# Low operands stored beside the high ones, and one 512-column product for both, in three down projections

### What does this kernel compute?

```python
def sq_relu_mlp(h, w1, w2):                      # first block, width 4096
    return jnp.square(jax.nn.relu(h @ w1)) @ w2
...
# layer 0: on x and on ctx (512 tokens); layer 1: on x alone (256 tokens)
x = x + gm * sq_relu_mlp(modulate(rms_norm(x, g_mlp[l]), sm, cm), w_mlp1[l], w_mlp2[l])
...
def conv_ffn(x, w_up, conv_w, conv_b, w_down):   # second block, two layers, width 3072
    h = causal_dwconv(x @ w_up, conv_w, conv_b)
    u, g = jnp.split(h, 2, axis=-1)
    return (u * jax.nn.gelu(g)) @ w_down
...
h = h + conv_ffn(rms_norm_2(h, ffn_norm_g[l]), ffn_w_up[l], ffn_conv_w[l], ffn_conv_b[l], ffn_w_down[l])
```

### Which lines change?

The low activations of these three down projections are written into the unused half of `g_hi` (columns 256 to 511, called `g2_lo`), beside the high ones. Where the new `wide_products` is used, the high weights then meet both in one matmul of 512 columns, and the low weights meet the high half in one of 256: two matmuls in place of three. The product with the low half lands in columns 256 to 511 of the PSUM bank, so the read-out adds two halves to `x`: the upper half first, a join with its own end, then the lower half as before. The last chunk of FFN 0 and the last chunk of FFN 1 keep three matmuls, as do the MLP of layer 0 and the up projections.

```diff
+        g2_lo = g_hi[:, :, SEQ:ALLT]
...
-                        PT(g_lo[:, 2 * j:2 * j + 2, 0:SEQ], ffn_p[:, :, :], g_hi[:, 2 * j:2 * j + 2, 0:SEQ].bitcast(F32),
+                        PT(g2_lo[:, 2 * j:2 * j + 2, :], ffn_p[:, :, :], g_hi[:, 2 * j:2 * j + 2, 0:SEQ].bitcast(F32),
                            ALU.subtract).then_inc(g_ready, 2)
...
+            def wide_products(o, wh, wl, both, k):
+
+                if k < KT - 1:
+                    mm(o, wh, both, start=(k == 0), stop=False)
+                    return mm(o[:, 0:SEQ], wl, both[:, 0:SEQ], start=False, stop=False)
+                mm(o[:, 0:SEQ], wl, both[:, 0:SEQ], start=False, stop=False)
+                return mm(o, wh, both, start=False, stop=True)
...
                     for m in range(2):
+                        wh, wl = w_hi[:, s, k, m * P:(m + 1) * P], w_lo[:, s, k, m * P:(m + 1) * P]
+                        if lo is None:
+                            last = wide_products(ps[:, bank + m, :], wh, wl, hi[:, k, :], k)
+                            continue
                         o = ps[:, bank + m, 0:cols.stop - cols.start]
...
-                            gemm_f_pair(n, g_hi, g_lo, width, (g_ready, G0[f"mlp{l}"], 8, it), at)
+                            gemm_f_pair(n, g_hi, None if l else g_lo, width, (g_ready, G0[f"mlp{l}"], 8, it), at)
...
-                            gemm_f(n, g_hi, g_lo, width, None, at)
+                            gemm_f(n, g_hi, None if l else g_lo, width, None, at)
...
-                            gemm_f_pair(n, g_hi, g_lo, slice(0, SEQ), (g_ready, G0[f"ffn{l}"] + 8 * third))
+                            gemm_f_pair(n, g_hi, None, slice(0, SEQ), (g_ready, G0[f"ffn{l}"] + 8 * third))
...
-                            gemm_f(n, g_hi, g_lo, slice(0, SEQ), None)
+                            gemm_f(n, g_hi, g2_lo if third == 2 and c == 11 else None, slice(0, SEQ), None)
...
+                if wide:
+                    for m in ms:
+                        t = tile0 + m
+                        last = STT(x[:, t, 0:SEQ], ps[:, bank + m, SEQ:ALLT], ada[:, l, part + t, 0:1], x[:, t, 0:SEQ],
+                                   ALU.mult, ALU.add)
+                    own.step(last)
+                    own.join()
...
+                if wide:
+                    own.step(TT(x[:, t, 0:SEQ], ps[:, b:b + 2, SEQ:ALLT], x[:, t, 0:SEQ], ALU.add))
+                    own.join()
                 TT(x[:, t, 0:SEQ], ps[:, b:b + 2, 0:SEQ], x[:, t, 0:SEQ], ALU.add).then_inc(psum_free, freed)
...
-                                gated(n, 2 * (c - 4), l, 40, at)
+                                gated(n, 2 * (c - 4), l, 40, at, wide=l == 1)
...
-                        added(n, 2 * (c - 8))
+                        added(n, 2 * (c - 8), wide=not (ends and c == 11))
```

More of the change, by code:

```diff
@@ L582, in gemm_f @@
                     for m in range(2):
+                        wh, wl = w_hi[:, s, k, m * P:(m + 1) * P], w_lo[:, s, k, m * P:(m + 1) * P]
+                        if lo is None:
+                            last = wide_products(ps[:, bank + m, :], wh, wl, hi[:, k, :], k)
+                            continue
                         o = ps[:, bank + m, 0:cols.stop - cols.start]
-                        wh, wl = w_hi[:, s, k, m * P:(m + 1) * P], w_lo[:, s, k, m * P:(m + 1) * P]
                         mm(o, wh, hi[:, k, cols], start=(k == 0), stop=False)
@@ L620, in part @@
                         for m in range(2):
+                            wh, wl = w_hi[:, s, k, m * P:(m + 1) * P], w_lo[:, s, k, m * P:(m + 1) * P]
+                            if lo is None:
+                                last = wide_products(ps[:, 2 * s + m, :], wh, wl, hi[:, k, :], k)
+                                continue
                             o = ps[:, 2 * s + m, 0:cols.stop - cols.start]
-                            wh, wl = w_hi[:, s, k, m * P:(m + 1) * P], w_lo[:, s, k, m * P:(m + 1) * P]
                             mm(o, wh, hi[:, k, cols], start=(k == 0), stop=False)
@@ L1258, in last_chunk @@
                         mm(o, wh, g_hi[:, k, 0:SEQ], start=(k == 0), stop=False)
-                        mm(o, wh, g_lo[:, k, 0:SEQ], start=False, stop=False)
+                        mm(o, wh, g2_lo[:, k, 0:SEQ], start=False, stop=False)
                         last = mm(o, wl, g_hi[:, k, 0:SEQ], start=False, stop=(k == KT - 1))
@@ L2075, in attention, with gated @@
                     out_lo(q0 + q)
-            def gated(n, tile0, l, part, at=same, bank=None, halves=None, ms=(0, 1)):
+            def gated(n, tile0, l, part, at=same, bank=None, halves=None, ms=(0, 1), wide=False):
                 if halves is None:
@@ L2093, in gated, with added @@
                     last.then_inc(psum_free, 1)
-            def added(n, tile0, at=same, freed=1, bank=None):
+            def added(n, tile0, at=same, freed=1, bank=None, wide=False):
                 dve.wait_ge(gemm_done, at(n + 1))
@@ L2327, in quarter @@
                         if early:
-                            gated(n, 2 * (c - 4), l, 40, at)
+                            gated(n, 2 * (c - 4), l, 40, at, wide=True)
                         if not ends:
@@ L2340, in quarter @@
                             dve.wait_ge(ghi_ready, up)
-                            TT(g_lo[:, 2 * c:2 * c + 2, 0:w], relu2[:, :, 0:w], g_hi[:, 2 * c:2 * c + 2, 0:w].bitcast(F32),
+                            TT(g2_lo[:, 2 * c:2 * c + 2, :] if l else g_lo[:, 2 * c:2 * c + 2, 0:w], relu2[:, :, 0:w], g_hi[:, 2 * c:2 * c + 2, 0:w].bitcast(F32),
                                ALU.subtract).then_inc(g_ready, 2)
@@ L2373, in _ @@
                 with dve.Fori(0, 3) as it:
+                    if l:
+                        own.enter(it, 4)
                     quarter(it, 0)
+                if l:
+                    own.leave(3)
                 quarter(None, 3)
@@ L2582, in ffn @@
                             dve.wait_ge(prod_hi, pair0 + 4)
-                            TT(g_lo[:, 6:8, 0:SEQ], ffn_p[:, :, :], g_hi[:, 6:8, 0:SEQ].bitcast(F32), ALU.subtract)\
+                            TT(g2_lo[:, 6:8, :], ffn_p[:, :, :], g_hi[:, 6:8, 0:SEQ].bitcast(F32), ALU.subtract)\
                                 .then_inc(g_ready, 2)
```

### What did one profiled run look like?

One profiled execution on the slowest core, in us unless ns is written; L12 is line 12 of the kernel. 1 busy time (PEld: TensorE's weight loads), 2 busy tenths in 40 slices (PEclk: granted clock), 3 DMA queues, 4 the chain that ended last, 5 costly groups with the idle time before them and its releaser, 6 DMA issues.

```text
span 1570.7 us, 27286 instructions
## 1 busy us (share of the span) xinstructions
PE 1541.4 (98%) x11058; PEld 1391.0 (89%) x11058; DVE 1126.6 (72%) x1740; ACT 744.2 (47%) x1064; POOL 162.8 (10%) x153
## 2 busy tenths in 40 slices
PE   9999999999999999989999999999999999999998
PEld 6786777788888888968999999999999999999998
DVE  5676669666666766867666578668786889887786
ACT  4215534222232323365444465666464667665554
POOL 0341000000000000410000010201020111021110
PEclk9999999999999999999999999999999999999999
DMA  9861243433443352425554542335555444545551
GB/s 390 326 247 56 107 161 115 154 121 130 167 143 134 134 208 68 167 85 184 188 186 162 188 163 105 135 135 179 177 183 186 162 171 179 188 162 208 179 180 52
DMA packets 36525, 257.76 MB, mean 164 GB/s; under 512 B 4087, under 2 KB 4088, under 8 KB 5968
## 3 DMA queue, kind: packets, MB, share of 16 engines
q1 hardware_dynamic: 29952, 211.85, 37.4%
q0 software_dynamic: 6480, 44.58, 7.6%
HBM read 255.37 MB, written 1.05 MB: 163 GB/s over the span
## 4 chain that ended last, share of the span: by engine, by line
PE 86%; DVE 7%; ACT 4%; issue 2%; DMA 1%; SPq 0%; DVEq 0%; ACTq 0%
PE ps L585 17%; PE ps L586 17%; PE ps L587 17%; PE ps L623 4%; PE ps L624 4%; PE ps L625 4%; PE ps L711 1%; PE ps L602 1%; PE ps L695 1%; PE ps L604 1%; PE ps L603 1%; PE ps L696 1%; PE ps L697 1%; DVE w_lo L1874 1%; ACT w_hi L1361 1%
## 5 line engine op out<-in xcount | busy, mean ns | idle before, releaser
L1361 ACT ACTIVATE w_hi<-w_raw 128x1024 fp32r<-128x1024 f32 x378 | 395.7, 1056 | 524.0 <-PE ps L587 293.0
L1874 DVE TENSOR_TENSOR w_lo<-w_raw,w_hi 128x1024 fp32r<-128x1024 f32 x375 | 468.2, 1253 | 139.1 <-ACT w_hi L1361 135.6
L585 PE MATMUL ps<-h_hi,w_hi 128*128 128x256 f32 (+1 forms) x1616 | 495.7, 307 | 1.8 <-DVE h_lo L1927 1.3
L587 PE MATMUL ps<-h_hi,w_lo 128*128 128x256 f32 (+1 forms) x1616 | 493.0, 305 | 0.0
L586 PE MATMUL ps<-h_lo,w_hi 128*128 128x256 f32 (+1 forms) x1616 | 493.0, 305 | 0.0
L585 PEld LDWEIGHTS ps<-h_hi,w_hi 128*128 128x128 f32 x1616 | 308.7, 191 | 19.9 <-issue 3.8
L587 PEld LDWEIGHTS ps<-h_hi,w_lo 128*128 128x128 f32 x1616 | 308.7, 191 | 13.1
L586 PEld LDWEIGHTS ps<-h_lo,w_hi 128*128 128x128 f32 x1616 | 308.8, 191 | 12.8
L623 PE MATMUL ps<-g_hi,w_hi 128*128 128x256 f32 (+1 forms) x448 | 140.8, 314 | 0.0
L625 PE MATMUL ps<-g_hi,w_lo 128*128 128x256 f32 (+1 forms) x448 | 140.4, 313 | 0.0
L624 PE MATMUL ps<-g_lo,w_hi 128*128 128x256 f32 (+1 forms) x448 | 140.4, 313 | 0.0
(11 more groups left out here) (377 smaller groups left out, 2471.8 us busy)
## 6 DMA issues: line engine op xcount, KB each, us to landing
w_raw<-in_w_stream SPq DMA_DIRECT2D x188, 1024.0 KB, 4.8
ada_r<-in_w_ada POOLq DMA_DIRECT2D x28, 1024.0 KB, 5.1
ada_g<-in_w_ada POOLq DMA_DIRECT2D x12, 1024.0 KB, 6.8
ada_r<-in_w_ada SPq DMA_DIRECT2D x4, 1024.0 KB, 14.7
ada_g<-in_w_ada SPq DMA_DIRECT2D x4, 1024.0 KB, 23.1
x<-in_x_in SPq DMA_DIRECT2D x2, 1024.0 KB, 6.4
w_raw<-in_w_stream SPq DMA_DIRECT2D x4, 512.0 KB, 18.9
p_inv<-in_pool_inv POOLq DMA_DIRECT2D x2, 512.0 KB, 7.3
```

The lines of the kernel that those rows point to most:

```text
L585: mm(o, wh, hi[:, k, cols], start=(k == 0), stop=False)
L587: last = mm(o, wl, hi[:, k, cols], start=False, stop=(k == KT - 1))
L1361: A(w_hi[:, n % 2, k, :].rearrange("p k n -> p (k n)"), w_raw[:, n % 4, k.start * CH:k.stop * CH], ACT.Copy)\
L1874: TT(w_lo[:, n % 2, k, :].rearrange("p k n -> p (k n)"), w_raw[:, n % 4, k.start * CH:k.stop * CH], w_hi[:, n % 2, k, :].rearrange("p k n ...
```

### How fast was the old version?

| what | before |
|---|---|
| median of three runs | 1575.19 us |
| the profiled execution's own time | 1572.52 us |
| its span, first instruction to last | 1570.7 us |
| mean granted TensorE clock, as a share of 2.4 GHz | 0.997 |
| TensorE matmuls, busy share of the span | 98% (11058 of them) |
| VectorE / ScalarE / GpSimd, busy share | 72% / 47% / 10% |
| chain that ended last: TensorE / VectorE / ScalarE | 86% / 7% / 4% |

### What was expected?

TensorE, busy for 98% of the span, was taken as the bound. Saving 7.9 us, less waits of 3.1 + 2.4 (pairs) and 1.3 + 1.4 + 0.55 (ends), gave +0.85 us on 1575.19: 1576.0 us, range 1571.3 to 1579.5.

### What happened to the run time?

Run time stayed within half a per cent, up by 0.41%.

The change takes 1577.89 us in the median (20 runs), the kernel before, on the same chips, 1571.89 (20 runs): the ratio is **1.0041, with an interval of 1.0032 to 1.0050**, some 6.4 us slower. The time lies in the forecast range, but by luck: the three runs of before that the forecast started from were 3.3 us above the median of the twenty. The difference was missed. +0.85 us was forecast, with a range that is -3.9 to +4.3 us as a difference; measured are 6.0 by the medians, about twice the 3.15 us that the forecast calls the least that can be told from no change.

The account below looks back on a forecast made before the run.

Parts of the forecast that it names:

- Both streams at a single width keep the fixed part, so I take 0.347: Down projections: a wide plus a narrow product take 0.347 us against 0.360 for three narrow, saving 7.9 us in all.
- the fixed part: The 0.013 us of each TensorE product that does not depend on its columns, at both widths.
- rival 3: Wide chunks: alternating widths cost what three narrow products cost, only the waits remain, 1583.9 us; chance 0.07.
- a sign of being wrong: Wide chunks taking over 5.6 us instead of 5.55, which would point to rival 3 or Rival 4.
- The bounds: For a wide and a narrow product together: 0.360 us, nothing saved, and 0.320 us, 24 us saved.
- Rival 4: Product stream: the fixed part is really small, all but 2.5 ns stays with a wide product, 1582.4 us; chance 0.04.
- The pairs: The chunk behind each pair waits for the doubled read-out: 3.1 us in MLP 1, 2.4 us in the FFNs.
- The ends: Longer read-outs delay TensorE by 1.3 us behind MLP 1, 1.4 behind FFN 0, 0.55 at FFN 1's last chunk.
- rivals 1 and 2: First: only the pairs wait, 1572.8 us, chance 0.18. Second: the read-outs stay hidden, full saving, 1567.3 us, chance 0.09.
- The pauses of about 1 us should leave the clock alone: TensorE's new waits would not lower its granted clock, so no cost was put on it.

Follow-up runs that it names:

- a1: Changed kernel with the wide product taken apart into two of 256 columns, layout and doubled read-outs kept: 1581.22 us, ratio 1.0057.
- a2: Changed kernel with the widths grouped in each tile, both wide products next to each other and both narrow ones: 1574.23 us, ratio 1.0022.
- b1: Changed kernel with the edits of a2, a3 and a4 together: 1565.71 us, ratio 0.9958 to the kernel before.
- a4: Changed kernel with the last quarter of MLP 1 and last third of each FFN back at three narrow products and one read-out: 1572.12 us, ratio 0.9994.
- a3: Changed kernel with the chunk behind each pair put into free banks 6 and 7, so it waits for no read-out: 1574.21 us, ratio 1.0012.
- c2: Kernel before, with VectorE delayed by unneeded instructions ahead of the last sums of squares of MLP 1 and FFN 0: 1578.13 us, ratio 1.0034.
- c1: Changed kernel with TensorE's waits behind MLP 1 and FFN 0 filled with 7 and 10 products that nobody reads: 1576.18 us, ratio 1.0026.

### Why was the prediction right or wrong, step by step?

1. **"Both streams at a single width keep the fixed part, so I take 0.347": the step that failed.** A stream that alternates costs 0.351 to 0.3535 for wide and narrow, 0.3525 in the mean: beyond the 0.351 from which rival 3 decides, and 5.64 us for a chunk of 16, over the 5.6 that the prediction names as a sign of being wrong. The stream saved 4.6 us and not 7.9; 4.0 of it shows in the stages (a1 against the change). The bounds were right (0.360 and 0.320), the choice between them was not: it took two rows at single widths for a row of both. Rival 3 was partly right: not all, but two fifths of the saving are lost to the alternation. Grouped, as in a2 and b1, one gets 0.348 to 0.349. Rival 4 falls with that: the fixed part is there, and grouping saves most of it. Why alternation costs this is open.
2. **The pairs: right.** In MLP 1 TensorE is held up by 0.97 - 0.235, and by 0.07 of the restart (the product behind it comes 0.31 later, not 0.235): 0.80 where 0.78 was forecast; in the FFNs, by the lines below, by 0.60 - 0.235 + 0.07 = 0.43 against 0.40. One part of it was off: from VectorE's end to TensorE's start it is 0.15 (767.25 to 767.40), not the 0.06 of the earlier trace rows; TensorE's own arrival 0.03 later and a restart 0.03 cheaper took back most of it.

```profile
1119.22 0.40 PE L577 MATMUL ps<-g_hi,w_hi 128*128 128x512 f32 x1
1119.82 0.47 PE L574 MATMUL ps<-g_hi,w_hi 128*128 128x512 f32 x1 [0.20 <-DVE x L2125]
```

3. **The ends: right in place, a little high.** Behind MLP 1 TensorE loses 0.90 (1.02 between starts less the usual 0.12; forecast 1.3), behind FFN 0 1.36 (forecast 1.4), before the last chunk 0.63 - 0.235 + 0.07 = 0.47 (forecast 0.55). With the pairs the waits are 8.5 us, forecast 8.75. So rivals 1 and 2, ends or read-outs that cost nothing, are out; a4 takes the ends' share away, with three of the ten pairs' waits.

```profile
923.70 0.28 PE L599 MATMUL ps<-h_hi,w_lo 128*128 128x256 f32 x1
924.72 0.35 PE L761 MATMUL ps<-cst,acc 128*128 128x1 f32 x2 [0.74 <-DVE sq L1898]
...
1561.74 0.39 PE L577 MATMUL ps<-g_hi,w_hi 128*128 128x512 f32 x1
1562.37 0.36 PE L1273 MATMUL ps<-g_hi,w_hi 128*128 128x256 f32 x1 [0.24 <-DVE w_lo L1889]
```

4. **"The pauses of about 1 us should leave the clock alone": wrong.** It rested on the slices of the earlier trace rows, which cannot show a fall of 3.4 us. A fall behind FFN 0 costs 1.6 us in the change's trace, and in those of a1, a3 and c2 one stands behind MLP 1 too. With the waits filled neither stands in the trace (c1); c2 brings both into the kernel before.

Sum for the profiled execution: 0.85 + 3.3 (saving too small) - 0.25 (waits smaller) + 1.6 (clock) = 5.5, and the trace has 2.30 + 0.03 + 1.04 + 1.57 + 0.53 = 5.5 from MLP 1 on. The last 0.9 of its 6.4 lie ahead of MLP 1. By the medians the difference was 5.2 us too low and the base 3.3 too high, which leaves the time only 1.9 above the forecast 1576.0.

### What carries over to other kernels?

When products of two widths share a stream, price the mixed stream as a case of its own, and put equal widths next to each other: of the 0.013 us that a merged product should save, 0.0075 to 0.0085 came back in turn and 0.011 to 0.012 grouped. A longer read-out was free only where the next user of its banks was far away; give that user other banks, and leave the last chunks of a stage, where the next norm is queued up behind them, as they were. A short wait of TensorE at the start of a stage can cost more than its length: look at the granted clock behind it, in the profile's stretches of 1 us, and where the wait can't be removed, filling it with products that nobody reads paid (c1).

### What was not expected of the hardware?

- Alternating 512 and 256 columns has two rhythms, 1.39 and 1.41 to 1.42 us for eight products, and changes between them from chunk to chunk with the same instructions; two of one width in a row (a2) gave 1.394 in the mean.
- Waits of 0.75 to 1.7 us at the two ends were followed by 3.4 us (twice 6.8, in a3 and c2) of a clock granted at half, 1.5 to 3.2 us lost, in some executions and not in others; waits of 1.3 and 1.5 us in the stage OD, RG were in none of the traces.
- TensorE starts 0.15 us behind the VectorE instruction that it waited for in all ten pairs here (767.25 to 767.40 in the one shown), and 0.06 in the row used for the forecast; why there are two values is open.
